# Two junctions tile by tile, and the first 32 expert rows weighed as two pieces

### What does this kernel compute?

```python
x = first_block(x)                 # two attention layers; ends with  rmsnorm(x + o @ c_w_out, final_norm)
for l in range(2):                 # second block; hc is a second stream, the context
    xn = rms_norm(h, norm1_g[l]) * (1 + mod[:, 1]) + mod[:, 0]
    q, k, v, ... = xn @ w_in[l]
    h = h + mod[:, 2] * mix(q, k, v, ...)          # attention, pooling, convolution, gates, w_out
    xn2 = rms_norm(h, norm2_g[l]) * (1 + mod[:, 4]) + mod[:, 3]
    h = h + mod[:, 5] * peer_ffn(xn2)

def peer_ffn(x):                   # 8 heads, 16 experts each: 128 items per token
    s = ...                                        # scores of 2 x 128 keys per head
    eidx, top_s = top 16 of the 16 x 16 best sums  # per head
    gate = softmax(top_s)
    hid = gelu(sum(x * u_emb[eidx]))               # an "u" row of 4 KB per token and item
    return sum(gate * hid * v_emb[eidx])           # a "v" row of 4 KB per token and item
```

### What was edited?

Three things. (1) `tile_by_tile` multiplies one tile by all four weight blocks, then the other; it takes the place of `rows_of` for the first block's last output projection and for q of runs 1 and 2. (2) At these junctions the norms, the transposes and the copies are done tile by tile: tile 0 while tile 1 is still at work; in run 2 tile 0's norm and transposes stand ahead of the last eight sums of run 1. (3) In runs 1 and 2 the first 32 items of tile 0 are two pieces of 16: v rows of the first piece alternate with u rows 16 to 31, and v rows of the second piece come one for two u rows of the next group. Left out of the diff are waits and names that follow from it.

```diff
@@ -413,9 +413,13 @@
         def weights_of(r, t):
             return held[:, :] if (r, t) == (0, 1) else wgt[:, t, :]
 
+        SPANS = [(0, 16), (16, 32), (32, 64), (64, 96), (96, 128), (0, 32)]
+        PIECES = {0: (0, 1, 2, 3, 4), 1: (5, 2, 3, 4)}
+        LAST_PIECE = 4
+
         def part(g):
 
-            return slice(HEAD_PAIR * g[0], HEAD_PAIR * g[0] + HEAD_PAIR) if g else slice(0, NSEL)
+            return slice(*SPANS[g[0]]) if g else slice(0, NSEL)
 
         def row(name):
             i = ROW_AT[name]
@@ -452,8 +456,14 @@
         items(0, "v", 0, b)
         items(0, "gate", 0, 0, 1)
         for r in (1, 2):
-            items(r, "u", 0, 0, HEAD_PAIR)
-            for i in range(1, T * GROUPS):
+            items(r, "u", 0, 0, 16)
+            for n in range(16):
+                items(r, "u", 0, 16 + n, 17 + n)
+                items(r, "v", 0, n, n + 1)
+            for n in range(16):
+                items(r, "u", 0, 32 + 2 * n, 34 + 2 * n)
+                items(r, "v", 0, 16 + n, 17 + n)
+            for i in range(2, T * GROUPS):
                 one_by_one(r, TILE_GROUPS[i], TILE_GROUPS[i - 1])
                 if i == GROUPS + 1:
                     items(r, "gate", 0, 0, 1)
@@ -602,6 +612,28 @@
                                 done(ins, *key, t, n)
                     if q < 3:
                         ins.then_inc(*step("pe", "weights", i))
+                release(i)
+
+            def tile_by_tile(name, lhs, key, ready=None):
+
+                blocks = []
+                for t in range(T):
+                    if ready:
+                        ready(t)
+                    for q in range(4):
+                        if t == 0:
+                            blocks.append(weights(name, q, 2, D))
+                        i, w = blocks[q]
+                        if q == 0:
+                            banks = [rot((*key, t, n)) for n in range(2)]
+                        for n, b in enumerate(banks):
+                            for kk in range(2):
+                                ins = pe.matmul(PS[:, b, :], lhs[:, 2 * q + kk, t * P:(t + 1) * P], w[:, kk, 512 * n:512 * n + 512],
+                                                start=(q == kk == 0), stop=(q == 3 and kk == 1))
+                            if q == 3:
+                                done(ins, *key, t, n)
+                        if t == T - 1 and q < 3:
+                            ins.then_inc(*step("pe", "weights", i))
                 release(i)
 
             def columns(name, n, key):
@@ -770,7 +802,7 @@
                     for t in range(T):
                         for g in range(2):
                             pe.wait_ge(*at("read", "oT", s, t, g))
-                    rows_of(w_name, OT, ("y", s))
+                    (tile_by_tile if s == "c" else rows_of)(w_name, OT, ("y", s))
 
                 project_out("ab", "ab_out")
                 mod1("c norm")
@@ -831,9 +863,24 @@
                 project_out("c", "c_out")
 
 
+            def input_turned(r, t):
+
+                pe.wait_ge(*at("xn", ("m", r), t))
+                turn(XN(("m", r))[:, t, :], ("xnT", ("m", r), t), KD)
+
             def qkv(r, names):
+                def input_ready(t):
+
+                    if r == 1 or t:
+                        input_turned(r, t)
+                    for g in range(2):
+                        pe.wait_ge(*at("read", "xnT", ("m", r), t, g))
+
                 for n in names:
-                    rows_of(f"{n}{r}", CNT if r == 3 else xnT, (n, r))
+                    if n == "q" and r:
+                        tile_by_tile(f"q{r}", xnT, ("q", r), input_ready)
+                    else:
+                        rows_of(f"{n}{r}", CNT if r == 3 else xnT, (n, r))
                 if r == 1:
                     mod1("key norm")
                 for n in names:
@@ -883,8 +930,9 @@
             def mixer(r):
                 l, s = RUN[r]
                 k0, nk = (0, 2 * S) if s == "x" else (S, S)
-                turn_norm(("m", r))
-                wait_norm(("m", r))
+                if r == 0:
+                    turn_norm(("m", r))
+                    wait_norm(("m", r))
                 qkv(r, "qkv")
                 if r == 2:
                     branches(r)
@@ -1018,9 +1066,12 @@
             mixer(1)
             peer_front(1)
             for t in range(T):
-                sum_rows(len(SUMS[1, t]))
+                sum_rows(len(SUMS[1, t]) - 8 * t)
                 for b in range(2 * t, 2 * t + 2):
                     state["user"][b] = ("acc", 1, 1)
+            state["banks"] = [6, 7]
+            input_turned(2, 0)
+            sum_rows(8)
             state["banks"] = list(range(8))
             mixer(2)
             peer_front(2)
...
@@ -1418,7 +1477,9 @@
                 for t in range(T):
                     put_turned(("oT", "c", t), KD, OT, t)
                 turn("gated c")
-                norm("final", H["x"], [("h_c",)])
+                for t in range(T):
+                    tile_norm("final", H["x"], t, ("h_c", t))
+                    tile_norm(("m", 1), H["x"], t, ("xn", "final", t))
 
             def modulation(l, part, only=None):
                 for n in range(12)[4:] if part else range(4):
@@ -1483,11 +1544,16 @@
             def mixer(r, before):
                 l, s = RUN[r]
                 nk = 2 * S if s == "x" else S
-                norm(("m", r), H[s], before)
                 if r == 0:
+                    norm(("m", r), H[s], before)
                     for n in range(EARLY_MOD):
                         modulation(l, 1, 4 + n)
-                norm_turn(("m", r))
+                    norm_turn(("m", r))
+                elif r == 1:
+                    norm_turn(("m", r))
+                else:
+                    tile_norm(("m", r), H[s], 1, *before)
+                    put_turned(("xnT", ("m", r), 1), KD, xnT, 1)
                 if r in (0, 2):
                     act.wait_ge(*at("lam_dots", r))
                     A(act.activation(lam2[:, :], lam2[:, :], ACT.Exp), "lam_exp", r)
@@ -1584,17 +1650,25 @@
                 A(act.activation(pick[:, t, part(g)], pick[:, t, part(g)], ACT.Exp), "top_exp", r, t, *g)
 
             def group_weights(r):
-                for t, g in TILE_GROUPS:
+                for t, g in [(t, g) for t in range(T) for g in PIECES[t]]:
                     top_exp(r, t, g)
                     gelu_exp(r, t, g)
-                    diags(len([k for k in SUMS[r, t] if k // HEAD_PAIR == g]))
+                    n = len([k for k in SUMS[r, t] if SPANS[g][0] <= k < SPANS[g][1]])
+                    if (r, t, g) == (1, 1, LAST_PIECE - 1):
+                        tile_norm(("m", 2), H["x"], 0, ("h_peer", 1, 0))
+                    if (r, t, g) == (1, 1, LAST_PIECE):
+                        diags(n - 4)
+                        put_turned(("xnT", ("m", 2), 0), KD, xnT, 0)
+                        diags(4)
+                    else:
+                        diags(n)
 
             modulation(0, 0)
             act.wait_ge(ctx_landed, 16)
             mixer(0, None)
             peer_front(0)
             first_block()
-            mixer(1, [("xn_written", "final")])
+            mixer(1, None)
             peer_front(1)
             group_weights(1)
             mixer(2, [("experts", 1, T - 1, GROUPS - 1), ("h_peer", 1, T - 1)])
...
@@ -1767,6 +1841,31 @@
                 ts(src, src, 1.0 / n, EPS, ALU.mult, ALU.add, tag=tag_ms)
                 v.wait_ge(*at(*rms))
                 D_(v.reciprocal(dst, dst))
+
+            def gain(g, scale, shift):
+
+                for name in (g, scale, shift):
+                    v.wait_ge(*row_wait(name))
+                stt(row(g), row(scale), 1.0, row(g), ALU.add, ALU.mult)
+                used(scale)
+
+            def tile_mean(s, t):
+
+                v.wait_ge(*at("sumsq", s, t))
+                ts(ss[:, t:t + 1], ss[:, t:t + 1], 1.0 / D, EPS, ALU.mult, ALU.add, tag=("meansq", s, t))
+
+            def tile_norm(s, h, t, g, shift=None, dst=None):
+
+                dst = XN(s) if dst is None else dst
+                v.wait_ge(*at("rms", s, t))
+                D_(v.reciprocal(rstd[:, t:t + 1], rstd[:, t:t + 1]))
+                stt(dst[:, t, :], h[:, t, :], rstd[:, t:t + 1], row(g), tag=() if shift else ("xn", s, t))
+                if shift:
+                    add(dst[:, t, :], dst[:, t, :], row(shift), "xn", s, t)
+                if t == T - 1:
+                    used(g)
+                    if shift:
+                        used(shift)
 
             def norm(s, h, g, free, scale=None, shift=None, dst=None):
 
@@ -1964,9 +2063,22 @@
                 pace("c")
                 silu_out("c", ("z_c",))
                 turn_to_v("gated c")
-                add_out(("h_c",), ("y", "c"), H["x"])
-                norm("final", H["x"], "final", [], dst=H["x"])
-                same("dve", "xn_written", "final")
+                beside("y c")
+                pace(None)
```

(72 more changed lines are left out.)

### What does the profiler show before the change?

How to read it: one execution, slowest core, us unless ns; L and a number is a source line. 1 busy time by engine, 2 the same in 40 slices (tenths; PEclk the granted TensorE clock), 3 DMA queues, 4 the chain that set the end, 5 groups by cost and what they waited for, 6 DMA issues and landing times.

```text
span 3472.7 us, 31268 instructions
## 1 busy us (share of the span) xinstructions
PE 2814.3 (81%) x10826; PEld 1529.2 (44%) x10826; DVE 2232.7 (64%) x4418; ACT 606.7 (17%) x1451; POOL 1600.7 (46%) x1556
## 2 busy tenths in 40 slices
PE   6999998887794899983777777699989867777776
PEld 3457577555342458471222222245744652222222
DVE  1421159798686866789666675586654596777745
ACT  1320021324202410110111111111014311111111
POOL 0000013323535664546777777535430057777775
PEclk8999999788897999996999999899999989999999
DMA  7563559889869798989999999879973399999999
GB/s 266 189 238 134 176 200 322 292 298 346 341 248 351 265 371 315 399 311 337 409 408 400 409 397 409 337 296 361 354 290 121 102 331 409 400 407 408 397 409 366
DMA packets 347192, 1112.98 MB, mean 320 GB/s; under 512 B 37155, under 2 KB 48611, under 8 KB 346140
## 3 DMA queue, kind: packets, MB, share of 16 engines
q0 software_dynamic: 223024, 811.71, 60.8%
q1 hardware_dynamic: 124012, 299.27, 24.0%
HBM read 1106.57 MB, written 4.29 MB: 320 GB/s over the span
## 4 chain that ended last, share of the span: by engine, by line
PE 45%; DMA 16%; POOL 15%; DVE 15%; issue 7%; ACT 2%; SPq 0%; DVEq 0%; ACTq 0%; POOLq 0%
PE PS L599 22%; POOL ring L1215 15%; PE PS L558 14%; DMA ring<-in_peer_v,eidx 9%; DMA ring<-in_peer_u,eidx 4%; DVE ring L1635 4%; PE PS L661 2%; PE PS L957 2%; PE PS L682 1%; DVE acc L1641 1%; ACT work L1230 1%; DVE work L1726 1%; DVE small L2042 1%; DMA ring<-mod_rows 1%; DVE work L1720 1%
## 5 line engine op out<-in xcount | busy, mean ns | idle before, releaser
L1215 POOL DMA_INDIRECT ring<-in_peer_u,eidx x768 | 796.4, 1037 | 1215.5 <-DVE ring L1635 443.9
L661 PE MATMUL PS<-ring,diag 128*128 128x512 f32 x1984 | 972.8, 614 | 424.9 <-DMA ring<-in_peer_v,eidx 299.8
L1215 POOL DMA_INDIRECT ring<-in_peer_v,eidx x768 | 794.3, 1034 | 493.2 <-DVE acc L1641 215.6
L1635 DVE SCALAR_TENSOR_TENSOR ring<-ring,PS 128x1024 f32<-128x1024 f32 x512 | 621.3, 1218 | 363.3 <-DMA ring<-in_peer_u,eidx 362.0
L661 PEld LDWEIGHTS PS<-ring,diag 128*128 128x128 f32 x1984 | 339.7, 191 | 1046.3 <-ACT diag L1258 564.7
L599 PE MATMUL PS<-wring,xnT 128*128 128x512 f32 x1472 | 643.6, 600 | 4.7 <-ACT xnT L1230 3.1
L558 PE MATMUL PS<-xnT,wring 128*128 128x128 f32 (+1 forms) x2896 | 477.0, 327 | 20.6 <-DMA wring<-in_ab_w_in 9.2
L558 PEld LDWEIGHTS PS<-xnT,wring 128*128 128x128 f32 x2896 | 437.7, 194 | 58.9 <-issue 20.9
L599 PEld LDWEIGHTS PS<-wring,xnT 128*128 128x128 f32 x1472 | 283.2, 193 | 358.0 <-issue 351.5
L1230 ACT ACTIVATE work<-PS 128x512 f32<-128x512 f32 (+4 forms) x333 | 181.3, 578 | 979.9 <-PE PS L599 463.4
L1258 ACT ACTIVATE diag<-const,small 128x128 f32<-128x128 f32 x496 | 192.2, 400 | 875.3 <-PE PS L661 848.5
(11 more groups left out here) (207 smaller groups left out, 1950.3 us busy)
## 6 DMA issues: line engine op xcount, KB each, us to landing
wring<-in_w_in SPq DMA_DIRECT2D x128, 1024.0 KB, 7.6
wring<-in_w_mod SPq DMA_DIRECT2D x48, 1024.0 KB, 8.5
wring<-in_peer_wq SPq DMA_DIRECT2D x24, 1024.0 KB, 7.5
wring<-in_ab_w_in SPq DMA_DIRECT2D x13, 1024.0 KB, 13.7
wring<-in_conv_out_w SPq DMA_DIRECT2D x12, 1024.0 KB, 7.0
wring<-in_w_out SPq DMA_DIRECT2D x12, 1024.0 KB, 7.1
ring<-in_peer_u,eidx POOLq DMA_INDIRECT x768, 7.5
ring<-in_peer_v,eidx POOLq DMA_INDIRECT x768, 7.5
```

Of the source, the lines that this page charges most:

```text
L661: ins = pe.matmul(PS[:, b + c, :], diag[:, state["summed"] % ND, :], ring[:, m % NG, 512 * c:512 * c + 512], start=(k == SUMS[r, t][0]), s ...
L1215: pool.indirect_dma_start(ring[:, m % NG, :], None, tables[kind], bass.IndirectOffsetOnAxis(ap=eidx[:, r % 2, t, k:k + 1], axis=0))\
L1635: v.scalar_tensor_tensor(out=slot, in0=slot, scalar=1.0, in1=row_input(t) if r else xn_peer[:, t, :], op0=ALU.mult, op1=ALU.mult, accum_ou ...
```

### What were the times without the change?

| what | us or share |
|---|---|
| median of three runs (lowest, highest) | 3470.91 (3467.76, 3472.4) |
| the profiled execution, its span | 3474.6, 3472.7 |
| TensorE matmuls busy | 2814.3 (81%) |
| VectorE busy | 2232.7 (64%) |
| GpSimd (issue of indirect DMA) busy | 1600.7 (46%) |
| ScalarE busy | 606.7 (17%) |
| memory read over the span | 1106.57 MB, 320 GB/s |

### What was predicted before the run?

Three places, each with its own limit: TensorE waiting 20.5 and 19.6 us at two projections, VectorE 97% and 96% busy at two expert starts. Gains of 12, 10 and 7 us, together 29 of 3470.9, gave 3442 us, range 3424 to 3464.

### Did it help?

About level: a run takes 0.50% more time than it did.

| what | before | after |
|---|---|---|
| median (lowest, highest) of 11 runs, us | 3472.04 (3460.25, 3473.62) | 3488.30 (3477.07, 3502.04) |
| ratio to before, 95% interval | | 1.0050 (1.0033 to 1.0066) |
| the profiled execution, its span, us | 3474.6, 3472.7 | 3477.75, 3475.9 |

The change made the kernel slower, by 0.50% (16 us between the medians). The profiled execution of the changed kernel lies at the lower end of its runs, and in it the output projection of the first block, ahead of everything that the change moves, already starts 13.7 us earlier than before (900.58 against 914.32 us). So stretches are compared from here on, each from an event at its start to one at its end, and not times from the start.

A forecast was written before the change was run, and what follows sets the result against it.

The forecast's parts named there:

- the second rows can flow as soon as 16 scores are weighed: Starts of the second and third run's experts: a quarter of the missing 28 us kept, a gain of 7 us.
- The junctions: Behind the first block and behind the second run's experts, TensorE's waits shrink: gains of 12 us and 10 us.
- about 8 for the transposes, their copies and a turn in the middle: Behind the first block's output projection: what stays of TensorE's 20.5 us wait, leaving a gain of 12 us.
- The rival that was named: Three projections (y, q, q) each leave their follower waiting 10 us for held weight blocks: about 3485 us; chance of slower 0.08.
- the 3 us that it gave the pieces: Starts of both expert stages: VectorE gains nothing and pays 3 us of extra weighing twice, within the 3485 us case.

### Why was the prediction wrong?

The prediction said 3442 us, 29 us faster; the kernel became 16 us slower (3488.3 against 3472.0 us, ratio 1.0050).

**The main cause.** In the expert stages of the second and third run (the two token layers) VectorE took no u row while it chose the second group of 32 items: 0 multiplies in the 20 and 19 us that the choice took, where the kernel before has 9 and 15 in windows of 21 and 34 us of the same choice. The weighing of the new first piece sets VectorE's row limit behind row 15, and no line lifts it until the next weighing. Rows lie in a ring of eight slots filled in order, so row 16, not yet used, stopped the indirect DMA for 22.4 and 34.8 us. With the pieces alone the kernel took 3502.2 us, 33.6 over the kernel before (3468.6 us beside it); with the one missing line added to the changed kernel it took 3456.5 us, 12 under it (ratio 0.9971, 0.9951 to 0.9990).

**The step that failed** is the term "the second rows can flow as soon as 16 scores are weighed", with a gain of 7 us kept for it. It took the order of rows as the only thing that holds them, and took for granted that VectorE would go on with u rows during the choice. In the diff the loop has `weigh` and `rows_free` as a pair, and the new call ahead of the loop has `weigh` alone: it could be read there. In place of a gain of 7 us the pieces cost 33.6 us.

**A second part of the same step.** Even with the limit lifted the pieces gained nothing that shows: 3456.5 us against 3455.0 us with the junctions alone. From the first issue of a stage to that of its 97th row it was then 5.2 us less than before in the second run and 8.5 us more in the third. In the third VectorE waits 12.4 us for the exponentials of the first piece, with the limit and without it, because ScalarE has them behind the copies of queries that are still being made. Moving them ahead shortened these 97 rows by 5.4 us, and the next wait was for TensorE, busy with queries until 2799.8 us. In both stages the choice of the second group now starts only behind the first piece's weighing, and the u rows of that group, whose turn in the ring has come, wait 5 us for it. Which of these would have to go for the pieces to pay was not tried.

**The junctions** were right in their mechanism, and at the places themselves in their size: 12 and 10 us were forecast. In the changed kernel's trace the stretch from the end of the first block's output projection to the end of q went from 50.7 to 39.9 us, and the one from the last expert sum of the second run to the end of q from 49.8 to 38.2 us, 10.8 and 11.7 us less. The whole kernel shows a part of that: with the junctions alone it took 3455.0 us, 13.6 under the kernel before (ratio 0.9959, 0.9945 to 0.9973), though its trace has 7.8 and 12.2 us less in the two stretches. Some is given back behind them. In all four traces with the new junctions the second run's expert stage took longer from its 97th row to its last, 540.9 to 543.2 us against 538.9 in both traces with the old ones; VectorE's norm of tile 0 now stands among those last rows. The mixer of the second run, from the start of k to the first row, took longer too, 552.2 to 554.5 us against 550.8 and 548.2; its cause stays open.

The forecast of the first junction kept "about 8 for the transposes, their copies and a turn in the middle" and took q at the 27.7 us of the projection ahead of it; q took 30.2 us before, with a granted clock of 0.75 in its first 10 us. Tile 0 is transposed right at the projection's end, but TensorE waits 6.42 us for the copies. The transposes end at 932.6 us, and the copies (`L1281`) start 5.3 us later, as ScalarE has the norms of tile 1 (`L1344`, `L1314`) ahead of them; ScalarE's timeline in the changed kernel:

```profile
936.24 1.06 ACT L1344 ACTIVATE work<-h_x 128x1024 f32<-128x1024 f32 x1 [1.62 <-DVE h_x L1800]
...
937.74 0.20 ACT L1314 ACTIVATE small<-small 128x1 f32<-128x1 f32 x1 [0.35 <-DVE small L1806]
937.85 1.06 ACT L1281 ACTIVATE xnT<-PS 128x512 f32<-128x512 f32 x2
```

So tile 0's chain did run beside the projection, and its last step queued behind tile 1's. The Trainium skill, page "PSUM — Partial Sum Buffer", section "Engine vs sequencer instructions", states that ScalarE's, VectorE's and GpSimd's queues are strictly first in, first out; the trace agrees, with 5.3 us here and 12.4 us at the exponentials. Besides, q's first tile took 16.5 and 16.7 us at the two junctions and the second 14.0 us; at the first junction a granted clock of 0.69 in the first 8 us of the former, against 1.00 in the latter, goes with it.

**The rival that was named** (blocks of weights held until the second tile, 10 us at each of three projections) didn't happen: in the stretches of both junctions, and in the projections right behind them, the trace has no wait of TensorE for a weight block. Its price, about 3485 us, was close to the measured time by accident, as the 3 us that it gave the pieces in each of the two expert stages were 9.4 and 23.8 us.

### What carries over to other kernels?

Where an engine's work is put between other steps under a limit, a new call that sets the limit needs the line that lifts it; before believing a forecast, list from the program which of the interleaved instructions stand in the window in which they are expected, and count them in the first trace. In a ring filled in order, one slot that isn't used stops all kinds of rows, so rows brought forward help only when the consumer of each kind is free at that time. At a tile-by-tile junction, look in each engine's program for steps of tile 1 that stand ahead of the last step of tile 0: here the copies came 5.3 us late by them. What putting the copies first would bring was not tried.

### What was not expected of the hardware?

The granted clock of TensorE after an idle stretch at a junction: with 6.4 us of idle ahead of q (before: 15.0 and then 1 us around the transposes) it was 0.69 on average in the first 8 us, so part of them at the lower of its two levels (1.2 and 2.4 GHz). Over the first 10 us of q it was 0.75 in both kernels. A shorter gap did not bring the full clock at once here. The windows are of the changed kernel, with the clock behind GpSimd's share.

```profile
931.00:939.00 8.00, 1.30 (x9) 0.87 (x9) 4.49 (x9) 3.67 (x8) 0.00 (x0) 0.89 0.97 385
939.00:947.00 8.00, 7.98 (x13) 3.51 (x14) 7.93 (x13) 0.00 (x0) 4.06 (x3) 0.69 0.23 68
957.00:971.00 14.00, 13.87 (x33) 6.26 (x34) 6.06 (x8) 1.61 (x4) 7.50 (x8) 1.00 1.00 383
```
